# Reordering the filter mixing, the head roots and two GpSimd waits in the spectral mixer of a two-block model

## What was changed

It touches the order of the work and the waits only. On VectorE the `eighths` of the filter move from behind those of the signal to a place between the short convolutions of the projection tiles 9 and 10, and the two operations on `turns_pm` move ahead of convolution 9. TensorE's wait for them ahead of the filter stage becomes `mixed` 2, and the wait for the signal's, `mixed` 3, moves ahead of the signal stage. On ScalarE the first `head_roots` move behind two more filter copies, and the high halves of two output tiles come one step later between the inverse copies. GpSimd no longer waits for `hn_y` ahead of its product with `x0t` and ahead of the fifth output tile.

```diff
--- before.py
+++ after.py
@@ -632,7 +632,6 @@
             TT(zt[:, :, :], zt[:, :, :], by_channel(fbias), ALU.mult).then_inc(S["pool_chain"], 1)
             low_pool(pool, "out2", 0, 2)
             tr_wait(pool, "x0")
-            pool.wait_ge(S["hn_y"], NT)
             pool.wait_ge(S["pool_chain"], 4)
             TT(zt[:, :, :], zt[:, :, :], x0t[:, :, :], ALU.mult).then_inc(S["pool_chain"], 1)
             pool.wait_ge(S["pool_chain"], 5)
@@ -643,9 +642,7 @@
                 TT(YA[:, g, :], prod[n % 2][:, 0, :], prod[n % 2][:, 1, :], ALU.subtract)
                 TT(YB[:, g, :], prod[n % 2][:, 2, :], prod[n % 2][:, 3, :], ALU.add).then_inc(S["y_ready"], 1)
             pool.wait_ge(S["pool_chain"], 6)
-            low_pool(pool, "out2", 2, 4)
-            pool.wait_ge(S["hn_y"], 2 * NT)
-            low_pool(pool, "out2", 4)
+            low_pool(pool, "out2", 2)
 
             for i in range(NT):
                 pool.wait_ge(S["row_ready"], i + 1)
@@ -878,7 +875,7 @@
                 two_terms(f, table(W_TIME, 2 * f), vCS[:, f, 0, :], table(W_TIME, 2 * f + 1), vCS[:, f, 1, :])\
                     .then_inc(*signal("time", f))
 
-            pe.wait_ge(S["mixed"], 3)
+            pe.wait_ge(S["mixed"], 2)
             arrived(pe, W_DFTK)
             arrived(pe, W_DFTK + 1)
             pe.wait_ge(S["tf_act"], 8)
@@ -909,6 +906,7 @@
             tr_wait(pe, "x0")
             turn_y2((4, 5, 6, 7), YF, range(NT), 0)
 
+            pe.wait_ge(S["mixed"], 3)
             arrived(pe, W_DFT)
             arrived(pe, W_DFT + 1)
             pe.wait_ge(S["tf_act"], 17)
@@ -1237,10 +1235,11 @@
 
             filter_copies(0, 3)
             tr_act(act, "x0", x0t, NT)
-            head_roots(1, slice(32, 64))
             filter_copies(3, 4)
             high_act(act, "out2", 1)
-            filter_copies(4, 9)
+            filter_copies(4, 6)
+            head_roots(1, slice(32, 64))
+            filter_copies(6, 9)
 
             def y2_copy(b):
 
@@ -1252,8 +1251,8 @@
             for j in range(4):
                 formed(act, "inverse", 2 * j + 1)
                 nc.scalar.activation(V[:, j, :], pb[:, (2 * j + 5) % 8, :], ACT.Copy).then_inc(S["tf_act"], 1)
-                if j < 2:
-                    high_act(act, "out2", j + 2)
+                if j in (1, 2):
+                    high_act(act, "out2", j + 1)
             for n, k in enumerate(PART_ORDER):
                 act.wait_ge(S["yh_dve"], n + 1)
                 nc.scalar.activation(ysq_h[:, n, :], YH[:, k, :], ACT.Square).then_inc(S["hn_sq_h"], 1)
@@ -1437,10 +1436,12 @@
             TT(sums_pm[:, 0, :, :], HF[:, :, :], HB[:, :, :], ALU.add)
             L(TT(sums_pm[:, 1, :, :], HF[:, :, :], HB[:, :, :], ALU.subtract))
             convolve(8)
-            convolve(9)
             dve.wait_ge(S["flt_act"], 3 + NT)
             TT(turns_pm[:, :, 0:2, :], sums_pm[:, :, 0:2, :], sums_pm[:, :, 2:4, :], ALU.add)
             L(TT(turns_pm[:, :, 2:4, :], sums_pm[:, :, 0:2, :], sums_pm[:, :, 2:4, :], ALU.subtract))
+            convolve(9)
+            eighths([sums_pm[:, :, k, :] for k in range(4)], [turns_pm[:, :, k, :] for k in range(4)],
+                    sums_pm[:, :, 0, :], sums_pm[:, :, 2, :])
             convolve(10)
             convolve(11)
 
@@ -1455,8 +1456,6 @@
             TT(turns_z[:, 0:2, :], zt[:, 0:2, :], zt[:, 2:4, :], ALU.add)
             L(TT(turns_z[:, 2:4, :], zt[:, 0:2, :], zt[:, 2:4, :], ALU.subtract))
             eighths([sums_z[:, k, :] for k in range(4)], [turns_z[:, k, :] for k in range(4)], zt[:, 0, :], zt[:, 2, :])
-            eighths([sums_pm[:, :, k, :] for k in range(4)], [turns_pm[:, :, k, :] for k in range(4)],
-                    sums_pm[:, :, 0, :], sums_pm[:, :, 2, :])
 
             def head_sums(half, squares):
 
```

## The computation

```python
def hyena_mixer(u, conv_w, conv_b, f_w_in, ..., f_bias):
    uc = short_conv_centred(u, conv_w, conv_b)
    x0, x1, v = jnp.split(uc, 3, axis=-1)
    h_fwd, h_bwd = hyena_filters(u.shape[1], f_w_in, ...)
    z = x1 * v
    z = bidirectional_long_conv(z, h_fwd, h_bwd) + z * f_bias   # rfft, product, irfft
    return x0 * z

def fourier_mixer(u):
    ug = u.reshape(B, L, N_FOURIER_GROUPS, HEAD_DIM)
    return jnp.fft.fftn(ug, axes=(1, 3), norm='ortho').real.reshape(B, L, D_FOURIER)

def mixer_sublayer(x, ...):
    proj = rmsnorm(x, norm_g) @ w_in
    y_hyena = hyena_mixer(proj[..., :3 * D_HYENA], ...)
    y_fourier = fourier_mixer(proj[..., 3 * D_HYENA:])
    y = head_rmsnorm(jnp.concatenate([y_hyena, y_fourier], axis=-1), mix_g)
    return x + y @ w_out
```

## Where the time went without the edit

| | |
|---|---|
| median of 3 runs | 1590.95 us (1590.09 to 1592.57) |
| the profiled execution's own time | 1592.57 us |
| its span in the profile | 1590.8 us |
| TensorE matmul (PE) busy | 1503.8 us, 95% |
| TensorE weight load (PEld) busy | 1008.4 us, 63% |
| VectorE (DVE) busy | 648.4 us, 41% |
| ScalarE (ACT) busy | 512.6 us, 32% |
| GpSimd (POOL) busy | 471.8 us, 30% |
| mean granted TensorE clock | 0.981 of full speed |

### Profiler output for the unedited kernel

How to read it: one execution, slowest core, us unless ns; L and a number is a source line. 1 busy time by engine, 2 the same in 40 slices (tenths; PEclk the granted TensorE clock), 3 DMA queues, 4 the chain that set the end, 5 groups by cost and what they waited for, 6 DMA issues and landing times.

```text
span 1590.8 us, 18918 instructions
## 1 busy us (share of the span) xinstructions
PE 1503.8 (95%) x7408; PEld 1008.4 (63%) x7409; DVE 648.4 (41%) x1092; ACT 512.6 (32%) x913; POOL 471.8 (30%) x250
## 2 busy tenths in 40 slices
PE   7999999999999999999999999998799998999996
PEld 6974566888878888878867777466444443433342
DVE  3155565223643333332143677673533232322234
ACT  4236565322443333322145432524111111111112
POOL 3440124444524444444424254532100000000000
PEclk9999999999999999999999899999799999999998
DMA  7333000232133223222313322318999999999995
GB/s 302 106 107 92 1 2 27 93 100 99 60 128 103 93 93 104 95 93 94 105 67 119 100 79 80 106 63 337 352 426 430 428 431 430 428 431 423 421 423 225
DMA packets 47272, 306.12 MB, mean 192 GB/s; under 512 B 6560, under 2 KB 6688, under 8 KB 33488
## 3 DMA queue, kind: packets, MB, share of 16 engines
q1 hardware_dynamic: 42256, 290.56, 47.2%
q0 software_dynamic: 4352, 12.25, 2.1%
q10 hardware_dynamic: 576, 2.10, 0.4%
HBM read 302.84 MB, written 4.19 MB: 193 GB/s over the span
## 4 chain that ended last, share of the span: by engine, by line
PE 77%; DMA 10%; DVE 6%; ACT 3%; issue 2%; POOL 2%; SPq 0%; DVEq 0%; ACTq 0%; POOLq 0%
PE banks L407 28%; PE banks L1092 11%; PE banks L437 10%; DMA ring<-experts 9%; PE banks L1123 4%; PE banks L2222 3%; PE banks L417 2%; PE banks L945 2%; PE banks L2151 2%; PE banks L1132 2%; PE banks L2167 2%; PE banks L2134 1%; PE banks L803 1%; PE banks L804 1%; PE banks L2138 1%
## 5 line engine op out<-in xcount | busy, mean ns | idle before, releaser
L370 POOL TENSOR_TENSOR arena_r<-ring,arena_r 128x1024 fp32r<-128x1024 f32 x143 | 351.9, 2465 | 437.8 <-ACT arena_r L355 418.6
L407 PE MATMUL banks<-hT_r,arena_r 128*128 128x512 f32 x1216 | 388.9, 391 | 3.3 <-DVE arena_r L1999 2.0
L355 ACT ACTIVATE arena_r<-ring 128x1024 fp32r<-128x1024 f32 x143 | 150.6, 1059 | 459.5 <-PE banks L407 301.4
L407 PE MATMUL banks<-arena_r 128*128 128x512 f32 x800 | 291.8, 390 | 0.0
L407 PEld LDWEIGHTS banks<-hT_r,arena_r 128*128 128x128 f32 x1216 | 228.7, 188 | 56.6 <-issue 7.2
L1092 PE MATMUL banks<-ring,arena 128*64 128x512 f32 x720 | 225.6, 614 | 13.6 <-DMA ring<-experts 12.4
L437 PE MATMUL banks<-arena_r 128*128 128x512 f32 x784 | 184.1, 389 | 2.5 <-POOL arena_r L370 1.9
L407 PEld LDWEIGHTS banks<-arena_r 128*128 128x128 f32 x800 | 150.5, 188 | 31.1 <-issue 0.2
L437 PEld LDWEIGHTS banks<-arena_r 128*128 128x128 f32 x784 | 146.9, 188 | 34.2 <-POOL arena_r L370 3.8
L1092 PEld LDWEIGHTS banks<-ring,arena 128*64 128x64 f32 x720 | 72.5, 141 | 150.8 <-issue 150.8
L1710 DVE TENSOR_TENSOR resid<-resid,banks 128x1024 f32<-128x1024 f32 x63 | 74.0, 1217 | 130.3 <-PE banks L1132 130.3
(11 more groups left out here) (443 smaller groups left out, 1876.6 us busy)
## 6 DMA issues: line engine op xcount, KB each, us to landing
arena<-experts SPq DMA_DIRECT2D x42, 2048.0 KB, 16.7
ring<-stream SPq DMA_DIRECT2D x162, 512.0 KB, 3.6
ring<-experts SPq DMA_DIRECT2D x37, 2048.0 KB, 16.4
ring<-experts SPq DMA_DIRECT2D x12, 1024.0 KB, 14.5
arena<-experts SPq DMA_DIRECT2D x12, 1024.0 KB, 16.3
ring<-experts SPq DMA_DIRECT2D x8, 512.0 KB, 11.8
resid<-x ACTq DMA_DIRECT2D x4, 512.0 KB, 5.6
grow<-grows POOLq DMA_DIRECT2D x4, 512.0 KB, 6.9
```

Source lines behind the costliest of these rows:

```text
L355: nc.scalar.activation(parts(name, m)[:, 0, :], tile(tile_n), ACT.Copy).then_inc(S["w_high"], 1)
L370: nc.gpsimd.tensor_tensor(w[:, 1, :], tile(tile_n), plain(w[:, 0, :]), ALU.subtract).then_inc(S["w_low"], 1)
L407: last = nc.tensor.matmul(pb[:, bank, :], w[:, a, k * P:(k + 1) * P], b[:, k, :], start=(k == 0 and part == 0), stop=(k == ND - 1 and part ...
```

## On the chip

The kernel now needs 0.91% more time.

| | before | changed |
|---|---|---|
| median | 1591.32 us (1590.09 to 1592.57, 4 runs) | 1606.8 us (1604.44 to 1608.35, 4 runs) |
| ratio to before | 1 | 1.0091, 95% interval 1.0078 to 1.0103 |
| profiled execution's own time, span | 1592.57, 1590.8 us | 1602.53, 1600.8 us |

The changed kernel is slower by 0.9%, some 14.5 us (0.0091 of 1591.3). The two spans differ by 10.0 us only: in the profiled execution of the changed kernel the work ahead of the mixer, which the change doesn't touch, was 2.7 us shorter, and what lies behind the mixer a little shorter too. So the mixer is compared stage by stage, from marks in the chain of waits and the timelines.

The account below looks back on a forecast made before the run. TensorE was taken to bound this stretch. Projection +1.0, late scalings +1.8, last scalings +1.0 and earlier products -0.5 made +3.3 us on 1590.95, set at 1594.9 us for possibly harsher contention, range 1590.8 to 1599.5.

Parts of the forecast that it names:

- nobody waited for the filter mixing in its old place: VectorE's six filter operations, 1.22 us each, 7.3 us in all: taking them out of their old place returns nothing.
- The moved mixing: Input projection: a GpSimd subtraction beside VectorE's long additions grows by 2.0 us, a later TensorE wait absorbs part; +1.0 us.
- The late scalings: Four Fourier head scalings, started at 1019.9 beside GpSimd's long products, end near 1024.6 or later, delaying TensorE's transposes; +1.8 us.
- The tail: Last pair of scalings beside GpSimd's fifth output subtraction takes 2.3 instead of 1.29 us; +1.0 us on the path.
- The gain of 0.5 us before the inverse: Ahead of the inverse transform: an earlier end of GpSimd's products can return about 0.5 us.
- The way to be not slower: Scalings run at their quiet rate, ending at 1022.5, and TensorE's order hides the rest, which gives 1590.5 us.

## Afterwards

### Why the prediction had the direction and missed the size

Forecast was a sum of 3.3 us on 1590.95, which is 1594.25, set at 1594.9 us because the contention might be harsher, in a range up to 1599.5; measured were 1606.8 us, 14.5 us more by the ratio of 1.0091. The main cause of the loss is that two edits act together: GpSimd's two long products were no longer held back until VectorE's four Fourier head scalings had run, and the roots that start those scalings came 5 us later. One scaling then lasted 4.98 us beside a GpSimd product of 4.83 us, TensorE idled 4.19 us ahead of its transposes and ran at a granted clock of 0.50 behind them. These two edits alone in the kernel before gave 1598.2 us instead of 1591.3, and 6.8 us more in the stage between the first channel product and the last inverse copy, called the middle here; with either one of them put back in the changed kernel this stage was within 0.31 us of before.

- **That nobody waited for the filter mixing in its old place was right.** With it put back there the projection returned to its length (59.33 us against 59.28 before), and TensorE's filter stage did not wait for it.
- **The moved mixing, forecast at +1.0 us, cost 2.86.** The step that failed is the size of this term. The forecast let one GpSimd subtraction grow by 2.0 us beside VectorE's long additions, and took part of that back from a later wait of TensorE. The subtraction did grow by 2.0 us (4.41 instead of 2.39), and TensorE waited 1.47 us for it. But the later wait took nothing back: it was 1.48 us instead of 1.20, as GpSimd's operation between the two subtractions was held too (4.45 instead of 2.85 us). Nor did the six moved operations keep their 1.22 us: three of them took 3.3 to 3.4 us beside the subtractions, and TensorE's wait for the last short convolution grew from 0.8 to 1.4 us. With the mixing put back, 2.81 us of the projection returned.
- **The late scalings, forecast at +1.8 us, cost 7.0.** The mechanism was the right one: late roots, then scalings beside GpSimd's products. The step that failed took the 4.65 us that the four scalings showed beside one short subtraction as their time beside long products too, as if they ran at a slower rate, 1.16 us each. What the runs show is no rate: a scaling is held until GpSimd's operation ends, 2.90 us beside the first product and 4.98 us beside the second, while the other two take 0.69. The four took 9.01 us, not 4.65. With GpSimd's first wait put back they took 2.50 us, as late as they were.
- **The granted clock was left out altogether.** Behind the idle 4.19 us it was 0.50, the lower of the two levels, from 1028 to 1032 us, and twelve transposes took 2.82 us where sixteen had taken 1.91. Of the middle's 7.02 us, 4.77 are waits of the transposes (0.58 + 4.19); the other 2.25 are the net of slow work behind them and small gains.
- **The tail, forecast at +1.0 us, cost 4.3.** That the last pair of Hyena scalings would meet GpSimd's fifth output subtraction, once its second wait was gone, was right. The step that failed is again the rate: it gave the pair 2.3 us, and they took 3.17 instead of 1.29, held once. TensorE's waits ahead of its transposes grew from 1.3 to 3.4 us, and the clock fell to 0.50: the twelve products behind took 4.54 instead of 2.77 us. The tail's edits alone in the kernel before cost 3.85 us in the stage and gave 1595.7 us.
- **The gain of 0.5 us before the inverse, from an earlier end of GpSimd's products, had no ground.** The step that failed has the wrong wait: in the kernel before GpSimd had idled 3.07 us between these products and the next additions, until VectorE's products of the signal stage were there (row below). With the first roots put back, GpSimd's products ended 0.7 us sooner in the stage than before, and TensorE still waited 0.51 us ahead of the inverse (0.52 before). In the changed kernel this wait is gone, but there TensorE itself comes some 7 us later.
- **The way to be not slower**, scalings at their quiet rate, needs the wait that the change took out. With that wait in place and the roots still late, the middle stage took 61.02 us against 60.99: the quiet rate would indeed have hidden the late roots. The moved mixing and the tail still made that kernel 1598.4 us.

The holding could be read in the trace of the kernel before. The answer on the scalings' line there, the four Fourier and the four Hyena ones (durations in ns, least, median, greatest):

```profile
L1474 DVE TENSOR_TENSOR arena<-arena,st x8: 677/688/2833, 1014.7 to 1066.5; 128x512 f32<-128x512 f32 x8
```

One of the Fourier scalings took 2.83 us and ended at 1018.78, 0.5 us behind the subtraction beside it (1018.23); the median took 0.69. And the subtraction of 2.35 us at 954.01, which the prediction took for one beside a quiet VectorE, had held a VectorE product to its end. Timeline of VectorE in the kernel before, 953 to 958 us:

```profile
954.62 2.29 DVE L1405 TENSOR_TENSOR arena<-arena 128x512 f32<-128x512 f32 x1
```

A product of the same line and shape took 0.69 us at 970.00. The row for the wait before the inverse, from GpSimd's timeline in the kernel before, 1028 to 1033 us:

```profile
1031.89 1.26 POOL L643 TENSOR_TENSOR arena<-arena 128x512 f32<-128x512 f32 x1 [3.07 <-DVE arena L1508]
```

The Trainium skill, page "SBUF — State Buffer", section "SBUF: two separate sides", says that VectorE and GpSimd share a pair of SBUF ports as an exclusive lock: a VectorE operation with two SBUF inputs and a GpSimd operation that reads SBUF don't share the bandwidth, the one that starts first holds it for its whole instruction. The trace agrees: 4.98 us for one scaling beside a 4.83 us product, 0.69 without.

What stays open: with the tail's edits put back in the changed kernel (GpSimd's second wait and the order of the two high halves), TensorE waited as briefly as before, at most 0.57 us at a time, and its clock fell all the same: the twelve products took 4.11 us. The kernel before with the first wait gone and the late roots had the same short waits in its tail and kept 1.00, its twelve products at 2.79 us. No run here tells these two apart.

### What to carry to other kernels

A wait that no data needs can be what keeps two engines apart: before it is taken out, look for the VectorE operations on the path that would then run beside a long GpSimd operation, and where both of their inputs lie in SBUF, count each that meets it as held until that operation ends, not as slowed by a factor. Then ask whether TensorE waits for them, since an idle stretch may be paid a second time in its clock: here twelve transposes behind the 4.19 us took 2.82 us, where sixteen had taken 1.91. Two edits that are each hidden by slack can use up the same slack, so test them together and one by one.

### What the runs showed of the hardware

- The granted clock fell to 0.50 behind waits of 4.19 us, and in the tail behind waits of 2.33 us at most, with 0.94 us a little ahead of them. Behind the 4.19 us it was 0.50 from 1028 to 1032 us, 0.67 from 1032 to 1034 us and 1.00 from 1034 to 1036.
- VectorE operations that read a PSUM bank as one input weren't held. The products of the signal stage, with one PSUM and one SBUF input, took 0.68 to 0.71 us each, also where GpSimd's additions ran beside them, while operations with both inputs in SBUF took up to 4.98 us.
- The holding goes both ways: one GpSimd subtraction took 4.39 us instead of 2.35 beside VectorE's long additions in the kernel before.
